# Filling the recurrence's gaps by single contraction steps, and an eight-point transform issued in two pieces

### What does this kernel compute?

```python
z = h @ w_in
z_a, g_a, z_b, u, v, gates = jnp.split(z, splits, axis=-1)
q, lf_f, lf_b, vv = hgrn_scan_inputs(z_a, lb_f, lb_b)      # 4 heads of 128
o_a, s_f, s_b = hgrn_bidir(q, lf_f, lf_b, vv, s0_f, s0_b)  # both directions, state from the context
o_a = rmsnorm(o_a, gnorm_w).reshape(bsz, t_len, A_WIDTH) * jax.nn.silu(g_a)
o_b = fourier_mix(z_b)          # fft2 over the 1024 tokens and 128 channels of each group, real part
o_c = spatial_gate(u, v, sgu_w, sgu_b, sgu_norm_w, n_chunks)
merged = g[:, :, 0] * (o_a @ w_branch[0]) + g[:, :, 1] * (o_b @ w_branch[1]) + g[:, :, 2] * (o_c @ w_branch[2])
```

### What does the change do?

The step `z` (one unit) becomes four steps `zk`, one contraction step each, and inside a unit the contraction step is now the outer loop and the bank the inner one. A table `GAPS` says how many of these pieces stand in each of the ten gaps (numbered from 0) of a head: behind levels 1 to 7 (gap 0 behind level 1, gap 1 behind level 2, and so on), behind the turn of the keys, between the two halves of `kv`, and behind `kv`. It is chosen so that units of three banks end where a gap ends. Before, gap 2 (between levels 3 and 4) held nothing in heads 0 and 1, and there was no gap inside `kv`. The gate projections `ga` of heads 1 and 2 are filled into heads 1 and 3 instead of 2 and 3, and the first preparation of the next head moves from ahead of level 3 to ahead of level 5. `kv` is cut into its two halves, and `fold` into its first two instructions and the remaining ten, with `wide v 0` between them.

```diff
--- before.py
+++ after.py
@@ -60,6 +60,7 @@
 MERGE_UNITS = 3 * len(MERGE)
 RING = 4
 Z_RAW, Z_PAIRS = 2, 3
+GAPS = {32: (4, 4, 3, 3, 2, 3, 3, 3, 3, 4), 36: (4, 4, 4, 4, 4, 3, 3, 4, 2, 4), 40: (4, 4, 4, 4, 4, 4, 4, 4, 3, 5)}
 ADA_AT = {NK - 1 + i: i for i in range(16)}
 
 
@@ -153,31 +154,36 @@
     steps += [("ada", 6), ("ada", 7)]
     steps += [("ada_turn",), ("modulate",), ("h_split",)]
 
-    def z_units(h):
-        return [("z", w, h, kh) for w in ("ff", "fb", "q", "i") for kh in range(2)]
+    def pieces(name, h):
+        return [("zk", name, h, kh, k) for kh in range(2) for k in range(4)]
 
     steps += [("zm", "i", 0, 0), ("zm", "ff", 0, 0), ("c_norm", 0), ("c_norm", 1), ("zm", "i", 0, 1), ("c_turn",)]
-    steps += [("zm", "ff", 0, 1), ("zc", "i"), ("zc", "ff"), ("z", "fb", 0, 0), ("z", "fb", 0, 1), ("z", "q", 0, 0)]
-    steps += [("prepare", 0, 0), ("z", "q", 0, 1), ("prepare", 0, 1), ("v_turn", 0), ("z", "ga", 0, 0), ("prepare", 0, 2)]
+    steps += [("zm", "ff", 0, 1), ("zc", "i"), ("zc", "ff")] + pieces("fb", 0) + pieces("q", 0)[:4]
+    steps += [("prepare", 0, 0)] + pieces("q", 0)[4:] + [("prepare", 0, 1), ("v_turn", 0)] + pieces("ga", 0)[:4] + [("prepare", 0, 2)]
     for h in range(H):
-        fill = z_units(h + 1) if h + 1 < H else [("z", "u", g, kh) for g in range(4) for kh in range(2)]
-        gate = [("z", "ga", h - 1, kh) for kh in range(2)] if h > 1 else []
-        steps += [("level", h, 0), ("v_turn", h) if h else ("z", "ga", 0, 1), ("level", h, 1), fill[0]]
-        steps += [("ctx_turn", h), ("level", h, 2), fill[1], ("ctx_state", h)] + gate[:1]
+        names = [("ff", h + 1), ("fb", h + 1), ("q", h + 1), ("i", h + 1)] if h + 1 < H else [("u", g) for g in range(4)]
+        if h in (1, 3):
+            names.insert(1, ("ga", {1: 1, 3: 2}[h]))
+        fill = [p for n in names for p in pieces(*n)]
+        if h == 0:
+            fill = pieces("ga", 0)[4:] + fill
+        counts = GAPS[len(fill)]
+        gap = [fill[sum(counts[:i]):sum(counts[:i + 1])] for i in range(len(counts))]
+        steps += [("level", h, 0)] + ([("v_turn", h)] if h else []) + [("level", h, 1)] + gap[0]
+        steps += [("ctx_turn", h), ("level", h, 2)] + gap[1] + [("ctx_state", h), ("level", h, 3)] + gap[2]
+        steps += [("level", h, 4)] + gap[3] + ([("o_turn", h - 1)] if h else [])
         if h + 1 < H:
             steps += [("prepare", h + 1, 0)]
-        steps += [("level", h, 3)] + gate[1:]
-        steps += [("level", h, 4), fill[2]] + ([("o_turn", h - 1)] if h else [])
-        steps += [("level", h, 5), fill[3], ("level", h, 6), fill[4], ("level", h, 7), fill[5], ("k_turn", h)]
+        steps += [("level", h, 5)] + gap[4] + [("level", h, 6)] + gap[5] + [("level", h, 7)] + gap[6] + [("k_turn", h)]
         if h + 1 < H:
             steps += [("prepare", h + 1, 1)]
-        steps += [fill[6], ("kv", h), fill[7]]
+        steps += gap[7] + [("kv", h, 0)] + gap[8] + [("kv", h, 1)] + gap[9]
         if h + 1 < H:
             steps += [("prepare", h + 1, 2)]
         steps += [("out", h)]
-    steps += [("z", "ga", H - 1, kh) for kh in range(2)]
-    steps += [("o_turn", H - 1)] + [("wide", "zb", k) for k in range(NK)] + [("fold",)]
-    steps += [("wide", "v", k) for k in range(NK)]
+    steps += pieces("ga", H - 1)
+    steps += [("o_turn", H - 1)] + [("wide", "zb", k) for k in range(NK)] + [("fold", 0), ("wide", "v", 0), ("fold", 1)]
+    steps += [("wide", "v", k) for k in range(1, NK)]
     for g in range(4):
         steps += [("dft", g, 0), ("dft", g, 1), ("vv_sq", g)]
     steps += [("first_units",)] + [("dft2", g, par) for g in range(4) for par in range(2)] + [("ws_turn",)]
...
@@ -815,25 +822,25 @@
                         nc.tensor.matmul(bank[:, 0:TC], w_hi, hc_lo[:, k, :], start=False, stop=False)
                         mm = nc.tensor.matmul(bank[:, 0:TC], w_lo, hc_hi[:, k, :], start=False, stop=(k == NK - 1))
                     mm.then_inc(S2.full, 1)
-                elif kind == "z":
-
-                    _, name, h, kh = st
-                    u = pair_of(z_index[st])
-                    pe.wait_ge(z_lo_done, z_index[st] + 1)
-                    for j, key in enumerate(z_jobs(st)):
-                        bank = G.bank(key) if kh else claim(G, key)
+                elif kind == "zk":
+
+                    _, name, h, kh, k = st
+                    unit = ("z", name, h, kh)
+                    u, kx = pair_of(z_index[unit]), 4 * kh + k
+                    if k == 0:
+                        pe.wait_ge(z_lo_done, z_index[unit] + 1)
+                    w_hi, w_lo = wz_hi[u][:, k, :], wz_lo[u][:, k, :]
+                    for j, key in enumerate(z_jobs(unit)):
+                        bank = G.bank(key) if kx else claim(G, key)
                         xh, xl = (h_hi, h_lo) if j < 2 else (hc_hi, hc_lo)
                         base, width = (j * HALF, HALF) if j < 2 else (0, TC)
                         cut = slice(base, base + width)
-                        for k in range(4):
-                            kx = 4 * kh + k
-                            w_hi, w_lo = wz_hi[u][:, k, :], wz_lo[u][:, k, :]
-                            nc.tensor.matmul(bank[:, 0:width], w_hi, xh[:, kx, cut], start=(kx == 0), stop=False)
-                            nc.tensor.matmul(bank[:, 0:width], w_hi, xl[:, kx, cut], start=False, stop=False)
-                            mm = nc.tensor.matmul(bank[:, 0:width], w_lo, xh[:, kx, cut], start=False, stop=(kx == NK - 1))
-                        if kh:
+                        nc.tensor.matmul(bank[:, 0:width], w_hi, xh[:, kx, cut], start=(kx == 0), stop=False)
+                        nc.tensor.matmul(bank[:, 0:width], w_hi, xl[:, kx, cut], start=False, stop=False)
+                        mm = nc.tensor.matmul(bank[:, 0:width], w_lo, xh[:, kx, cut], start=False, stop=(kx == NK - 1))
+                        if kx == NK - 1:
                             mm.then_inc(G.full, 1)
-                    if not kh:
+                    if kx == 3:
                         mm.then_inc(z_used, 1)
                 elif kind == "v_turn":
                     h = st[1]
@@ -912,9 +919,9 @@
                             mm = turn(bank[:, cc * P:(cc + 1) * P], src[:, 4 * (j % 2) + cc, j // 2, :])
                         mm.then_inc(S2.full, 1)
                 elif kind == "kv":
-                    h = st[1]
-                    for j in range(4):
-                        bank = claim(S2, st + (j,))
+                    _, h, half = st
+                    for j in (2 * half, 2 * half + 1):
+                        bank = claim(S2, ("kv", h, j))
                         if j == 0:
                             pe.wait_ge(*S2.drained(("k_turn", h, 3)))
                         a = j % 2
@@ -1256,13 +1263,13 @@
                     evict(st[1], 0, 2)
                     if st[1] == "i":
                         split_z(5)
-                elif kind == "z":
-                    _, name, h, kh = st
-                    split_z(z_index[st] + 2)
-                    if kh == 0:
-                        continue
-                    for j in range(len(z_jobs(st))):
-                        evict(name, h, j)
+                elif kind == "zk":
+                    _, name, h, kh, k = st
+                    if k == 0:
+                        split_z(z_index[("z", name, h, kh)] + 2)
+                    if (kh, k) == (1, 3):
+                        for j in range(len(z_jobs(("z", name, h, kh)))):
+                            evict(name, h, j)
                 elif kind == "v_turn":
                     h = st[1]
                     for j in range(3):
@@ -1657,23 +1664,22 @@
                         nc.vector.tensor_tensor(X2[:, :, 0, :], X2[:, :, 0, :], pair[:, :, 1:2].to_broadcast([P, nb, m]),
                                                 ALU.mult).then_inc(x_ready, 1)
                 elif kind == "kv":
-                    h = st[1]
-                    B = hb[h % 2]
+                    _, h, half = st
                     tot = totals[:].rearrange("p (c a) -> p c a", a=2)
                     dve.wait_ge(x_ready, x_at(h, LEVELS, 1))
                     dve.wait_ge(*S2.drained(("ctx_state", h)))
-                    for half in range(2):
-                        banks2 = [take(S2, st + (2 * half + a,)) for a in range(2)]
-                        for i in range(4 - half):
-                            for a in range(2):
-                                ch = 4 * half + i if a == 0 else 7 - 4 * half - i
-                                nx = ch + 1 if a == 0 else ch - 1
-                                ins = nc.vector.scalar_tensor_tensor(S[:, a, nx, :], S[:, a, ch, :], tot[:, ch, a:a + 1],
-                                                                     banks2[a][:, i * P:(i + 1) * P], ALU.mult, ALU.add)
-                            step(ins)
+                    banks2 = [take(S2, ("kv", h, 2 * half + a)) for a in range(2)]
```

(32 more changed lines are left out.)

### Where does the old version spend its time?

The page is one execution under the profiler, slowest core; times in us unless marked ns, Lnnn a source line. Parts: engine busy times, 40 slices in busy tenths (PEclk is TensorE's granted clock), DMA queues, the critical chain, the costliest instruction groups (busy, mean ns, idle before and its releaser), DMA issues.

```text
span 1774.7 us, 21572 instructions
## 1 busy us (share of the span) xinstructions
PE 1659.4 (94%) x8097; PEld 1377.6 (78%) x8097; DVE 1074.9 (61%) x1202; ACT 785.2 (44%) x954; POOL 277.6 (16%) x259
## 2 busy tenths in 40 slices
PE   8999999999999999999999989819999999999994
PEld 2787888888887888888878868708888888888883
DVE  3546454655423353254363555468898889889887
ACT  4634233334222511211121133327777877777783
POOL 1020202020000100012121210061222123122203
PEclk9999999999999999999999999859999999999997
DMA  8220000110112111143434433378999999999998
GB/s 342 89 72 24 19 24 25 31 30 25 36 42 84 48 48 42 54 137 107 137 96 148 138 107 127 123 272 309 394 391 395 399 386 400 397 397 388 396 378 299
DMA packets 149110, 326.34 MB, mean 184 GB/s; under 512 B 9104, under 2 KB 71216, under 8 KB 148016
## 3 DMA queue, kind: packets, MB, share of 16 engines
q1 hardware_dynamic: 144144, 307.55, 46.9%
q0 software_dynamic: 4896, 17.83, 3.8%
HBM read 300.18 MB, written 25.17 MB: 183 GB/s over the span
## 4 chain that ended last, share of the span: by engine, by line
PE 89%; DVE 6%; ACT 2%; DMA 1%; issue 1%; POOL 0%; SPq 0%; POOLq 0%; DVEq 0%; ACTq 0%
PE bank L1088 10%; PE bank L1090 10%; PE bank L1089 10%; PE bank L1008 7%; PE bank L1009 7%; PE bank L1010 7%; PE bank L831 5%; PE bank L832 5%; PE bank L833 5%; PE bank L742 3%; PE bank L886 2%; PE bank L758 2%; PE bank L1031 2%; PE bank L857 1%; PE bank L1033 1%; PE bank L1032 1%
## 5 line engine op out<-in xcount | busy, mean ns | idle before, releaser
L1891 DVE TENSOR_TENSOR w_lo<-r_w,w_hi 128x2048 fp32r<-128x2048 f32 x186 | 424.3, 2289 | 57.0 <-ACT w_hi L1423 56.9
L1423 ACT CAST w_hi<-r_w 128x2048 fp32r<-128x2048 f32 x186 | 356.7, 1918 | 83.0 <-PE bank L1090 83.0
L1088 PE MATMUL bank<-w_hi,m_x 128*128 128x512 f32 x512 | 206.0, 402 | 1.5 <-ACT m_x L1429 1.5
L1090 PE MATMUL bank<-w_hi,m_x 128*128 128x512 f32 x512 | 200.9, 392 | 0.0
L1089 PE MATMUL bank<-w_lo,m_x 128*128 128x512 f32 x512 | 200.3, 391 | 0.0
L1535 DVE TENSOR_TENSOR wm<-r_v,wm 128x512 fp32r<-128x512 f32 x72 | 59.3, 827 | 190.5 <-ACT wm L1203 190.4
L1203 ACT CAST wm<-r_v 128x512 fp32r<-128x512 f32 x72 | 43.4, 622 | 289.8 <-DMA r_v<-in_w_in 209.0
L1008 PE MATMUL bank<-h_hi,wm 128*128 128x512 f32 x384 | 152.6, 397 | 0.0
L1009 PE MATMUL bank<-h_lo,wm 128*128 128x512 f32 x384 | 149.4, 389 | 0.0
L1010 PE MATMUL bank<-h_hi,wm 128*128 128x512 f32 x384 | 149.4, 389 | 0.0
L831 PE MATMUL bank<-h_hi,wz 128*128 128x512 f32 x352 | 142.8, 406 | 0.0
(11 more groups left out here) (354 smaller groups left out, 3309.9 us busy)
## 6 DMA issues: line engine op xcount, KB each, us to landing
r_w<-in_exp_w SPq DMA_DIRECT2D x192, 1024.0 KB, 7.9
r_v<-in_w_in SPq DMA_DIRECT2D x112, 256.0 KB, 3.0
r_c<-in_ada_w SPq DMA_DIRECT2D x16, 1024.0 KB, 5.4
r_v<-in_w_branch SPq DMA_DIRECT2D x24, 256.0 KB, 6.3
r_w<-in_ada_w SPq DMA_DIRECT2D x4, 1024.0 KB, 7.6
r_a<-in_x SPq DMA_DIRECT2D x8, 512.0 KB, 14.8
moe<-r_w SPq DMA_DIRECT2D x8, 512.0 KB, 4.0
r_v<-in_x SPq DMA_DIRECT2D x8, 512.0 KB, 5.1
```

What stands on the lines that cost most here:

```text
L1088: nc.tensor.matmul(bank[:], x_hi, whi[to][:, k, cut], start=first, stop=False)
L1090: mm = nc.tensor.matmul(bank[:], x_lo, whi[to][:, k, cut], start=False, stop=last)
L1423: nc.scalar.copy(whi[slot(u)], raw[slot(u)]).then_inc(hi_done, 1)
L1891: nc.vector.tensor_tensor(wlo[slot(u)], raw[slot(u)], whi[slot(u)].bitcast(F32), ALU.subtract).then_inc(lo_done, 1)
```

### How fast was the old version?

| | us |
|---|---|
| median of three runs | 1776.17 (1773.99 to 1777.17) |
| the profiled execution | 1776.59 |
| its span in the trace | 1774.7 |
| TensorE busy (matmul) | 1659.4 (94% of the span) |
| VectorE busy | 1074.9 (61%) |
| ScalarE busy | 785.2 (44%) |
| TensorE's share of the chain that ended last | 89% |

### What did the forecast say?

The prediction took TensorE to bound the kernel from 140 to 580 us, busy 416.66 of 440 us. It summed 22 + 9 - 3 = 28 us less, giving 1748 us, with a range of 1741 to 1761.

### Faster or slower?

New time over old: 0.9829, so faster.

| | before | after |
|---|---|---|
| median, us (runs) | 1776.39 (4) | 1745.55 (4) |
| lowest to highest, us | 1773.99 to 1777.17 | 1744.34 to 1746.75 |
| the profiled execution, us | 1776.59 | 1746.75 |
| its span, us | 1774.7 | 1744.8 |

The ratio of the times is 0.9829 with a 95% interval of 0.9812 to 0.9846: 30.8 us faster. The prediction of 1748 us, range 1741 to 1761, holds.

What follows compares the result with a forecast made beforehand.

Steps and rivals of the forecast that it cites:

- The idle time: TensorE's waits at level 4 of heads 0 and 1, inside kv and at v: nearly all of 22 us won back.
- level 4's 4.3 us a head: Level 4 of heads 0 and 1 waits 4.3 us each, since nothing stood behind level 3.
- The clock: TensorE from 140 to 580 us: at 0.97 some 11 to 13 us of full speed missing, 9 taken as won.
- What is added: 3 us charged in all, estimated, for waits from shortened fillings and for three banks claimed at once.
- The shorter fillings: Between levels: three two-bank pieces of 1.37 us leave a 5.9 us period; the VectorE and ScalarE chain should just fit.
- in head 2 behind level 5: Around level 5 of head 2, with output turn and preparation there, the chain may not fit; part of the 3 us.
- Three banks claimed at once: Claiming three banks at once costs something, included in the 3 us charged in all.
- What follows only moves earlier: What follows the stage is started by its end and should only move earlier; no size of its own.

### Why was the prediction right?

The forecast was 28 us less, 1748 us, made of three terms: 22 us of idle time won, 9 us of clock won, 3 us of new waits charged. The kernel took 30.8 us less, 1745.55 us. The main cause is that TensorE, which bounds this stage, now finds matmuls where it stood idle for VectorE: over the same 2835 matmuls its idle time fell from 23.5 to 2.6 us, and their busy time by 11.3 us, as the granted clock rose from 0.98 to 1.00. In the terms of the forecast the traces give 22.2 + 11.3 - 1.4 = 32.1 us, the stage's 32.2. So two terms were off, both to the careful side, and the total did not come right by errors that cancel.

**The idle time (forecast 22 us won).** The size is right. Before, the second half of kv, the step that forms the chunk states, waited 11.1 us over four heads for VectorE's state steps; level 4 of the recurrence waited 4.3 us in each of two heads; and the projection v waited 2.5 us for a weight split that stood behind the whole transform. None of these waits is left. Undone one at a time they came back: with the filling between the halves of kv moved behind kv the four waits were 11.1 us again and the kernel took 1762.07 us, 16.5 more; with the transform in one piece v waited 2.5 us again (1746.97 us, which the medians alone would not set apart from 1745.55); with no filling behind level 3 in heads 0 and 1 level 4 waited again, 5.6 us in all, and the kernel took 1753.60 us, 8.1 more.

**What was missed in that term: the preparation.** The prediction put all of level 4's 4.3 us a head down to the empty gap behind level 3. The gap alone brought back 2.2 us a head for the first half of the level and 0.9 and 0.3 for the second, 5.6 of 8.6 us. The rest goes with the first preparation of the next head, which the change also moved: in the kernel before it stood in VectorE's order between the matmuls of level 3 and their merge, in both heads. With the gap empty and the preparation back ahead of level 3 the wait in head 0 was 4.0 us, with 1.75 us of preparation between matmuls and merge, and the kernel took 1757.21 us. In head 1 the wait stayed at 2.2 us: there the preparation ran before the matmuls of level 3, since the unit that it reads ended earlier, so head 1's share was not put back. That the total of this term still fitted is because the change took away both causes.

**The clock (forecast 9 us won).** The mechanism was right and the term too small: the busy time fell by 11.3 us. At the upper level of 2.4 GHz (granted clock 1.00) matmuls of 512 columns start 0.23 us apart, behind the waits 0.43 us, the 1.2 GHz level (granted clock 0.51 from 147 to 150 us, in level 4 of head 0). Level 4 took 3.83 us behind that wait, 1.79 us now. Counted by start times, the matmuls behind the seven waits of before were 13.0 us slower than undisturbed ones; what makes the 1.7 us between this and the stage's 11.3 is open. The Trainium skill, TensorE: Matmul & The Clock Gate, "HAM oscillation — how this bites in real kernels", tells of a kernel whose matmuls start at the lower level again after each wait for data. Here the waits are for VectorE, and the traces agree in part: in the kernel before the level fell behind six of the seven waits.

**What is added (3 us charged).** Too much: 1.4 us. The shorter fillings fit nearly everywhere: three two-bank pieces between two levels gave a period of 5.9 us, as worked out, without a wait. The new waits came at one place, as foreseen in head 2 behind level 5, where the turn of the output and the preparation stand ahead of the level's merge: 0.66 and 0.79 us, with the granted clock at 1.00. With the preparation ahead of level 3 instead, these two waits were gone. Three banks claimed at once cost nothing that the times show: with that order of steps alone in the kernel before, the time was 1776.01 us against 1776.17 us.

**What follows only moves earlier.** Right: from the transform's matmuls to the end it took 1180.0 us before and 1179.8 us after.

**Does the sum close?** By the traces, undoing the transform's cut, the filling inside kv, and the gap behind level 3 together with the preparation gives back 2.8 + 15.4 + 11.6 = 29.8 us of the stage's 32.2, by medians 1.4 + 16.5 + 11.7 = 29.6 of 30.8. The three were not undone in one kernel, and the move of one head's gate projection into another head's filling was not undone by itself. About 1.5 us of idle time stay open, 1.2 of them head 1's wait, 4.3 us before and 2.2 with 0.9 in the variant that did not put its preparation back, and about 1 us of busy time.

### What carries over to other kernels?

Where one engine bounds a stage and its work can be cut, list each point at which it waits for a dependent chain on another engine, measure that chain, and put just that much independent work there. Half of this gain came from one place, between two halves of a step whose second half needed the banks that four short dependent VectorE steps (0.62 us each) still had to read; giving that half other banks would be another way, and was not tried. Whole units were enough wherever a head had as many units as gaps (25.4 of 30.8 us in all); here a finer cut paid only where they ran out. Look also at what the partner engine has queued ahead of the work that is waited for: 1.75 us of early preparation in VectorE's order, between the matmuls and their merge, was part of a 4 us wait.

### What did the runs show of the hardware?

The same wait did not always cost the same clock. In the kernel before, TensorE waited 2.8 us inside kv in each of four heads. These are the stretches from the first matmul behind the wait to the last slow one in heads 0 and 2, one of like length in head 3, and the one behind the wait of 2.5 us at v; the granted clock is the number behind POOL:

```profile
194.81:198.50 3.69, 3.69 (x15) 3.52 (x16) 0.64 (x3) 0.00 (x0) 0.00 (x0) 0.54 0.00 0
388.08:393.10 5.02, 5.02 (x21) 4.30 (x22) 2.79 (x8) 0.00 (x0) 0.00 (x0) 0.66 0.00 0
479.11:483.46 4.35, 4.35 (x25) 3.86 (x26) 2.23 (x7) 0.00 (x0) 0.00 (x0) 1.00 0.00 0
560.23:563.84 3.61, 3.61 (x9) 2.89 (x10) 0.94 (x2) 0.62 (x1) 0.00 (x0) 0.55 0.44 145
```

The 12 matmuls of kv alone took 2.90, 2.36, 1.71 and 1.60 us, against 1.34 undisturbed, which looks like a falling price. It is not, because in heads 1 and 2 the slow stretch reached further into the filling behind them (4 and 7 matmuls of 0.43 us, then one in between). Counted to its end it cost 1.9 us in each of heads 0 to 2, and 0.26 us in head 3, where the clock stayed at 1.00. At v it cost 1.8 us in the kernel before, and with the transform in one piece, behind the same wait, 0.3 us at a granted clock of 1.00. In the kernel before with only the order of steps inside a unit changed, the clock did not fall behind head 0's wait either (1.60 us, then 0.23). With no filling inside kv the four waits of 2.8 us cost 4.3 us of busy time: the clock fell in heads 0 and 1 and not in heads 2 and 3. Level 4's waits of 4.3 us cost 2.0 us in head 0 and 3.3 in head 1.

So behind a wait of 2.5 or 2.8 us the price in these traces was either about 0.3 us or 1.6 to 1.9, and behind the same wait it differed from one trace to the next. A wait's idle time can be read from one trace and forecast; the clock behind it only as a sum over many waits, with a spread of some us. Whoever reads the price of a wait must follow the matmuls until they are back at 0.23 us, across the border of the step that waited. Waits of 0.66 and 0.79 us left the granted clock at 1.00 (338 to 346 us of the kernel after).
